# Hybrid pool and S5 layer on 8 cores: kernel banks moved into the state loop, one queue for their spreading, and a scan by tree on two engines

## The chip, the cores and the metric

The kernel runs as one program on the 8 cores of one Trainium2 chip. Each core computes 16 context tokens and 128 latent tokens of its own, and nothing is sent between cores. The metric is the device time of the slowest core in microseconds. A core has a matrix engine (TensorE, PE in the profile), a vector engine (VectorE, DVE), a scalar engine (ScalarE, ACT), GpSimd (POOL) and a queue engine (SyncE, SP), which run their own instruction streams and meet on semaphores.

## The reference, cut to what matters

The layer is applied once to a context (128 tokens) and once to latents (1024 tokens). The diagonal state-space part of it is where the change lies:

```python
def _ssm_mixer(u, p, h0):
    ...
    for d in range(2):
        rev = d == 1
        a_bar, b_bar = _discretize(...)
        bu = jnp.einsum("gnp,blgp->blgn", b_bar, uc)
        if h0 is not None:
            bu = bu.at[:, -1 if rev else 0].add(a_bar * h0[d])
        _, h = lax.associative_scan(_combine, (jnp.broadcast_to(a_bar, bu.shape), bu), reverse=rev, axis=1)
        cmat = lax.complex(...)
        y = y + jnp.real(jnp.einsum("gpn,blgn->blgp", cmat, h))
        finals.append(h[:, 0] if rev else h[:, -1])
    y = jax.nn.gelu(y.reshape(bsz, n, D_SSM))
    out = y * jax.nn.sigmoid(jnp.dot(y, p["ssm_w_glu"]))
    return out, finals

def _layer(x, cvec, p, rows, h0):
    sh1, sc1, g1, sh2, sc2, g2 = _adaln(cvec, p["w_ada"], p["b_ada"])
    h = _rmsnorm(x, p["norm_mix"]) * (1 + sc1) + sh1
    proj = jnp.dot(h, p["w_in"])
    pool_out = _pool_mixer(proj[..., :D_POOL], ...)
    ssm_out, finals = _ssm_mixer(proj[..., D_POOL:], p, h0)
    mix = jnp.dot(jnp.concatenate([pool_out, ssm_out], axis=-1), p["w_out"])
    x = x + g1 * mix
    h = _rmsnorm(x, p["norm_mlp"]) * (1 + sc2) + sh2
    f = jnp.square(jax.nn.relu(jnp.dot(h, p["w_mlp1"])))
    x = x + g2 * jnp.dot(f, p["w_mlp2"])
    return x, finals
```

There are 32 groups of 16 channels with 64 complex states each, and two directions.

## The kernel before

**Stages.** The norm and the input projection run over 9 tiles (to about 135 us in the profile). Then come the pooling windows, the state-space part (about 150 to 245 us), the GLU and the output projection, and the MLP (from about 284 us), where TensorE streams the weights.

**The state-space part.** Tokens are cut into chunks of 8 (`L`). For a group, `to_state` turns the chunk inputs into states with four matmul passes (the *state loop*, L1490: 32 groups, three PSUM banks in turn). The copies out of PSUM are made by ScalarE for the forward half of the partitions (`states_out`, L739), and for the backward half by VectorE in the first 22 groups (`N_SHARED`, L1134) and by ScalarE in the last 10 (L742). The states of the 8 cores' chunks are then *folded* in three levels (`fold_level`): GpSimd does the first 12 groups of `G_ORDER`, VectorE the other 20, in two halves of 10. The second half of VectorE needs the states of all groups. What is left is a *scan* over the 16 rows of chunks (`NR`) by a(8): VectorE does it row by row for all 32 groups, with four instructions a row (L1163 to L1167), after the ends of the context (L1151 to L1160). `own_states` copies the result into `HF` (ScalarE L785, VectorE L1174), and the matmuls L1541 turn it into outputs.

**The local part.** What a token gets from its own chunk comes by small matrices, the *kernels*: 32 of 16 x 240 (`kernel_bank`, four banks of 8 groups, 144 matmul passes each, L1471 to L1480). ScalarE copies them to `KK` (`kernels_out`, L750). Sixteen transfers (`spread_kernels`, L352, 128 KB each with pieces of 512 bytes) lay them out as `LOC`: half 0 from SyncE's queue, half 1 from SyncE's and ScalarE's. The matmuls L1531 use `LOC`, and stand ahead of L1541 in TensorE's stream, with a few matmuls that have no use but to be work (`keep_clock`, L1520) between them. GpSimd clears a column of `HF` (L606, `hf_pad`) once all of `LOC` has landed, and both `own_states` wait for that.

**The weight stream.** All weights come in units of 1 MB in a fixed order through a ring of four slots of 8 KB a partition (`RAW`, `raw`). `load_unit(n)` waits until the unit that was in the slot is used. Units 12 and 13 hold the pooling weights, 14 to 21 eight units of adaLN weights (two for each half `h` from 6 to 9, `ada_half`, L1296), 22 the GLU weights, 23 to 26 the output projection.

SyncE's stream is in the order in which it is written: one wait holds up all behind it.

## Time and profile before

| | us |
|---|---|
| median of 3 runs (422.46 to 426.94) | 425.41 |
| the profiled execution | 425.85 |
| its span on the slowest core (core 4; the cores: 415.0 to 424.1) | 424.1 |
| TensorE busy | 334.3 (79%) |
| VectorE busy | 316.2 (75%) |
| ScalarE busy | 187.1 (44%) |
| GpSimd busy | 118.1 (28%) |

The span runs from the first to the last instruction of a core. The time of the profiled execution is 1.75 us longer than the span. A share of the span is an average over stages: in the MLP TensorE has 99% and more, and between 150 and 250 us every engine has gaps.

### The profile page before, as it was taken

The page shows a single profiled execution, that of the slowest core. Times are in us where ns is not written, and L with a number is a line of the kernel's source. Part 1 is how long each engine was busy: PE and PEld are TensorE (multiplying, and loading weights), DVE is VectorE, ACT ScalarE, POOL GpSimd, SP SyncE. Part 2 cuts the span into 40 slices and gives each one's busy share as a digit, 9 for nine tenths or more (in the row PEclk, how much of TensorE's full clock was granted, in tenths as well). Part 3 has the DMA queues.
Part 4 walks back from the last instruction along what each step waited for, and adds up shares of the span by engine and source line. Part 5 has one row for each costly group of instructions (what it writes and reads, how often), then busy time and mean ns, then how long its engine had stood idle before and what let it go on. Part 6 is the DMA issues. An engine that isn't in the chain of part 4 may idle for free.

```text
span 424.1 us, 8411 instructions; the slowest of 8 cores (415.0 to 424.1 us)
## 1 busy us (share of the span) xinstructions
PE 334.3 (79%) x3442; PEld 295.5 (70%) x3442; DVE 316.2 (75%) x599; ACT 187.1 (44%) x317; POOL 118.1 (28%) x132
## 2 busy tenths in 40 slices
PE   1245958988969989876620999759999998999992
PEld 1144733876857869765520779649999998999992
DVE  5849954999996699957994638963988987757734
ACT  4114323654422528374210668523666665455421
POOL 0008548899712708997000000000000000000000
PEclk9999968999998999988665899989999999999998
DMA  8999396444200205188397425698767776777201
GB/s 222 316 327 333 110 303 193 119 180 152 98 2 3 48 7 219 15 232 210 77 221 248 144 114 178 232 300 295 277 253 267 281 255 247 252 266 274 101 2 56
DMA packets 21317, 78.75 MB, mean 186 GB/s; under 512 B 6688, under 2 KB 10912, under 8 KB 12960
## 3 DMA queue, kind: packets, MB, share of 16 engines
q1 hardware_dynamic: 19440, 77.55, 55.6%
q10 hardware_dynamic: 1840, 0.67, 0.9%
q8 instruction: 27, 0.44, 0.4%
q14 instruction: 10, 0.08, 0.1%
HBM read 75.23 MB, written 0.62 MB: 179 GB/s over the span
## 4 chain that ended last, share of the span: by engine, by line
PE 49%; DVE 26%; ACT 7%; DMA 6%; issue 6%; POOL 4%; ACTq 1%; DVEq 0%; POOLq 0%
PE psum L1558 21%; PE psum L1559 8%; DMA local<-kernels 4%; PE psum L1296 4%; PE psum L1490 3%; DVE w_lo L1031 3%; DVE square_sum L1003 3%; DVE psum L986 2%; DVE z_lo L1016 2%; DMA raw<-stream 2%; DVE to_state_t L987 1%; DVE to_state_t L988 1%; ACT w_hi L667 1%; PE psum L1520 1%; PE psum L1396 1%
## 5 line engine op out<-in xcount | busy, mean ns | idle before, releaser
L1031 DVE TENSOR_TENSOR w_lo<-raw,w_hi 128x2048 fp32r<-128x2048 f32 x37 | 84.7, 2291 | 27.5 <-ACT w_hi L667 27.5
L667 ACT ACTIVATE w_hi<-raw 128x2048 fp32r<-128x2048 f32 x37 | 70.6, 1911 | 20.5 <-PE psum L1559 20.3
L1558 PE MATMUL psum<-h_mlp,w_hi 128*128 128x288 f32 x256 | 64.4, 346 | 0.0
L1558 PE MATMUL psum<-hidden,w_hi 128*128 128x288 f32 x256 | 63.1, 341 | 1.4 <-DVE hidden L1243 1.4
L1296 PE MATMUL psum<-raw,cond 128*32 128x128 f32 x768 | 33.5, 341 | 33.2 <-DMA raw<-stream 16.4
L1559 PE MATMUL psum<-h_mlp,w_lo 128*128 128x144 f32 x256 | 59.2, 231 | 0.0
L1559 PE MATMUL psum<-hidden,w_lo 128*128 128x144 f32 x256 | 58.8, 230 | 0.0
L1296 PEld LDWEIGHTS psum<-raw,cond 128*32 128x32 f32 x768 | 27.7, 138 | 37.2 <-issue 27.4
L1559 PEld LDWEIGHTS psum<-h_mlp,w_lo 128*128 128x128 f32 x256 | 49.8, 194 | 0.0
L1558 PEld LDWEIGHTS psum<-hidden,w_hi 128*128 128x128 f32 x256 | 48.3, 188 | 1.6 <-DVE hidden L1243 1.6
L1558 PEld LDWEIGHTS psum<-h_mlp,w_hi 128*128 128x128 f32 x256 | 48.9, 191 | 0.4 <-issue 0.4
L1559 PEld LDWEIGHTS psum<-hidden,w_lo 128*128 128x128 f32 x256 | 49.0, 191 | 0.0
L1325 PE MATMUL psum<-w_in_hi,z_hi 128*128 128x512 f32 x72 | 32.2, 448 | 12.3 <-DVE proj L1025 6.5
L543 POOL TENSOR_TENSOR x<-x,scale 128x1024 f32<-128x1024 f32 x9 | 19.5, 2170 | 45.2 <-DVE scale L1039 29.3
L806 ACT ACTIVATE lo_sum<-psum 128x288 f32<-128x288 f32 x26 | 10.7, 410 | 46.0 <-PE psum L1559 46.0
L1327 PE MATMUL psum<-w_in_hi,z_lo 128*128 128x512 f32 x72 | 29.7, 413 | 0.0
L1326 PE MATMUL psum<-w_in_lo,z_hi 128*128 128x512 f32 x72 | 29.7, 413 | 0.0
L1325 PEld LDWEIGHTS psum<-w_in_hi,z_hi 128*128 128x128 f32 x72 | 14.5, 202 | 15.0 <-issue 6.8
L1191 DVE TENSOR_TENSOR gemm_sum<-lo_sum,psum 128x288 f32<-128x288 f32 x26 | 11.8, 452 | 15.6 <-ACT lo_sum L806 14.9
L1490 PE MATMUL psum<-u_chunks,to_state 128*128 128x155 f32 x128 | 19.6, 305 | 4.4 <-ACT states L742 2.7
L631 ACT ACTIVATE ada_row<-psum 128x128 f32<-128x128 f32 x12 | 3.3, 276 | 43.7 <-PE psum L1296 36.7
L739 ACT ACTIVATE states<-psum 64x256 f32<-64x256 f32 x64 | 14.7, 279 | 16.9 <-PE psum L1490 15.5
(284 smaller groups left out, 714.4 us busy)
## 6 DMA issues: line engine op xcount, KB each, us to landing
raw<-stream SPq DMA_DIRECT2D x63, 1024.0 KB, 6.3
x<-x_tiles SPq DMA_DIRECT2D x9, 512.0 KB, 9.1
raw_in<-w_in_ssm SPq DMA_DIRECT2D x2, 1024.0 KB, 20.9
local<-kernels SPq DMA_DIRECT2D x12, 128.0 KB, 5.5
x_own_sb<-x_own SPq DMA_DIRECT2D x1, 576.0 KB, 6.0
y_out<-h_mlp_full SPq DMA_DIRECT2D x2, 288.0 KB, 2.1
b_raw<-b_in SPq DMA_DIRECT2D x1, 512.0 KB, 23.8
c_signed<-c_in SPq DMA_DIRECT2D x1, 512.0 KB, 15.8
```

The source lines that it names most:

```text
L543: GP.tensor_tensor(x, x, SCL[0][:, :, cond_of(t):cond_of(t) + 1].to_broadcast([P, KB, P]), ALU.mult).then_inc(s.z, 1)
L667: S.activation(split_bufs(w)[0], raw_of(w)[:], ACT.Copy).then_inc(s.w_hi, 1)
L739: S.activation(dst[f], columns[f].rearrange("p c (r e) -> p c e r", e=L), ACT.Copy).then_inc(s.s_ev, 1)
L1003: V.tensor_reduce(SS[t % 2][:], SQ[:].rearrange("p k t -> p t k"), mybir.AxisListType.X, ALU.add).then_inc(s.sq_sum, 1)
L1031: tt(lo[:, c], raw_of(w)[:, c], hi[:, c].bitcast(F32), ALU.subtract).then_inc(s.w_lo_v, 1)
L1296: last = mm(ada_rows(h)[32 * t:32 * t + 32, :], CV[:, 4 * kh + k, :], RAW[n % RING][:, k * 512 + t * P:k * 512 + (t + 1) * P], start=(kh = ...
L1325: mm(out, sh, mh, start=first, stop=False)
L1326: mm(out, sh, ml, start=False, stop=False)
L1327: return mm(out, sl, mh, start=False, stop=last)
L1490: last = mm(PS[:, state_bank(n), c * (ULAT + UROW):(c + 1) * (ULAT + UROW)], WT[:, g, c, :], UF[:, g, UPAD:], start=(c == 0), stop=True, s ...
L1558: mm(o[:, 0:HL], hi[:, c], rows[:, k, :], start=(first and k == k0), stop=(last and k == k1 - 1), skip_group_check=True)
L1559: ins = mm(o[:, 0:OWN], lo[:, c], rows[:, k, 0:OWN], start=False, stop=(last and k == k1 - 1), skip_group_check=True)
```

## The change

- `KK` becomes two buffers. `kernels0` lies in the bytes of ring slots 0 and 1, which are free once the pooling weights are used. `kernels1` is the old place.
- Kernel bank 0 is computed after state group 2 and bank 1 after group 5; banks 2 and 3 take the place of 0 and 1 behind group 21. Behind the state loop there is none left. `kernels_out` moves with them: bank 0 after group 2, bank 1 after group 5, bank 2 after group 22, bank 3 after group 25.
- Both halves are spread by SyncE's queue, 8 transfers each. ScalarE issues none.
- As slots 0 and 1 are taken until half 0 has been spread (SyncE waits for `loc`), the adaLN units are permuted: `h` 6 is in units 14 and 15, `h` 7 in 18 and 19, `h` 8 in 16 and 17, `h` 9 in 20 and 21. `h` 6 runs after state group 8 instead of 24.
- The load of `pool_w` no longer waits for the context projection.
- The scan becomes a tree of 7 steps (`SCAN`) with four instructions each over many rows at a time. It needs powers a(16) to a(64), three squarings more (18 instructions of VectorE ahead of the pooling windows). VectorE scans its own 20 groups with temporaries and coefficients in PSUM (8 more small copies), GpSimd its own 12. `own_states` waits for both.
- GpSimd clears `win_rows0` before instead of after the last tables, at a new address.

```diff
-ADA_STATES = {24: 6, 28: 7}
+ADA_STATES = {8: 6, 28: 7}
...
+    SCAN = ((1, 2, 1, 0), (3, 4, 2, 1), (7, 8, 4, 2), (15, 16, 8, 3), (11, 16, 4, 2), (5, 4, 2, 1), (2, 2, 1, 0))
+
+    def complex_step(eng, dst, x, swapped, ar, ai, tmps, post, settled, done=None):
+
+        a = post(eng.tensor_tensor(tmps[0], x, ar, ALU.mult))
+        b = post(eng.tensor_tensor(tmps[1], swapped, ai, ALU.mult))
+        settled(a)
+        settled(post(eng.tensor_tensor(dst, dst, tmps[0], ALU.add)))
+        settled(b)
+        ins = eng.tensor_tensor(dst, dst, tmps[1], ALU.add)
+        return ins.then_inc(done, 1) if done else post(ins)
...
+    def scan_rows(eng, gs, ar, ai, tmps, post, settled, done):
+
+        ng = gs.stop - gs.start
+        for first, step, back, power in SCAN:
+            rows = slice(first, NR, step)
...
-        sp.wait_ge(s.ctx_mm, 1)
         sp.dma_start(PWS[:].rearrange("p i d -> p (i d)"), pool_w[:]).then_inc(s.pw_in, 16)
-        for n in range(FIRST_ADA3 + 2, N_UNITS):
+        for n in (18, 19):
+            load_unit(n)
+        spread_kernels(sp, 0, range(L))
+        for n in (16, 17):
+            sp.wait_ge(s.loc, 16 * L)
+            load_unit(n)
+        spread_kernels(sp, 1, range(L))
+        for n in range(FIRST_ADA3 + 6, N_UNITS):
             if n == FIRST_GLU + RING:
                 sp.wait_ge(s.fin, 1)
+                sp.wait_ge(s.fin_g, 1)
...
-            if n in KERNELS_AT:
-                half = KERNELS_AT.index(n)
-                spread_kernels(sp, half, range(half, L, half + 1))
             load_unit(n)
...
         GP.memset(HF[:, G * 2 * 19:], 0.0).then_inc(s.fold_g, 1)
+        tmps = [t[:].rearrange("p e g r -> p (e g r)") for t in TG[0:2]]
+        own = slice(G_DVE, G)
+        context_ends(GP, own, ...)
+        scan_rows(GP, own, ..., s.scan_g)
         gp.wait_ge(s.loc, 16 * 2 * L)
...
-        for b in range(2, 4):
-            kernels_out(b)
         ada_out(8)
-        spread_kernels(act, 1, range(0, L, 2))
         ada_out(9)
...
+        for i in range(3, 6):
+            squared_power(i, i == 5)
         dve.wait_ge(s.pad, 3)
...
-        for r in range(1, NR):
-            post(tt(TSM[0][:], last[:, :, :, r - 1], ar_of(3, shape), ALU.mult))
-            made = post(tt(TSM[1][:], ST[:, ::-1, L - 1, :, r - 1], AI[3][:], ALU.mult))
-            settled(made - 1)
-            then(tt(last[:, :, :, r], last[:, :, :, r], TSM[0][:], ALU.add))
-            ins = tt(last[:, :, :, r], last[:, :, :, r], TSM[1][:], ALU.add)
...
+        context_ends(V, own, ...)
+        scan_rows(V, own, ..., s.scan)
         dve.wait_ge(s.scan, 1)
+        dve.wait_ge(s.scan_g, 1)
...
             if n == CTX_AT:
                 ctx_projection()
+                kernel_bank(0)
             if n == CTX_AT + 3:
+                kernel_bank(1)
                 ctx_means()
             if n == N_SHARED - 1:
-                kernel_bank(0)
-                kernel_bank(1)
+                kernel_bank(2)
+                kernel_bank(3)
...
-        kernel_bank(2)
-        kernel_bank(3)
         states_taken(pe, G)
```

**TensorE, the state loop.** The rows L1490 (L1534 in the changed kernel) are states, two matmuls for a group; L1441 is the context projection, L1450 the context means, L1471 the first matmuls of a bank, L1296 an adaLN unit. Before, from group 0 on:

```order
L1490 MATMUL psum<-u_chunks,to_state 128x155 x6
L1441 MATMUL psum<-raw_49,z_near_ctx 32x512 x4
L1441 MATMUL psum<-raw_50,z_near_ctx 32x512 x4
L1490 MATMUL psum<-u_chunks,to_state 128x155 x6
L1450 MATMUL psum<-ctx_mats_sb,u_near_ctx 128x16 x4
L1490 MATMUL psum<-u_chunks,to_state 128x155 x32
L1471 MATMUL psum<-from_state,b_bwd 16x112 x8
L1474 MATMUL psum<-from_state,b_bar 16x112 x8
```

In the changed kernel, from the end of bank 1 on (bank 0 stands between L1481, the context projection, and the states of groups 3 to 5):

```order
L1524 MATMUL psum<-d_diag,identity 16x16 x4
L1491 MATMUL psum<-ctx_mats_sb,u_near_ctx 128x16 x4
L1534 MATMUL psum<-u_chunks,to_state 128x155 x6
L1336 MATMUL psum<-raw_51,cond 32x128 x16
L1336 MATMUL psum<-raw_52,cond 32x128 x16
L1534 MATMUL psum<-u_chunks,to_state 128x155 x26
L1515 MATMUL psum<-from_state,b_bwd 16x112 x8
L1518 MATMUL psum<-from_state,b_bar 16x112 x8
```

Two banks and the first adaLN half now stand ahead of group 9, and a pair of banks still stands behind group 21.

**SyncE's queue from `pool_w` on.** `raw_49` to `raw_52` are ring slots 0 to 3. Before:

```order
L492 DMA pool_w_sb<-pool_w 128x512
L463 DMA raw_49<-stream 128x2048
L463 DMA raw_50<-stream 128x2048
L463 DMA raw_51<-stream 128x2048
L463 DMA raw_52<-stream 128x2048
L352 DMA local<-kernels 16x16x128 x8
L463 DMA raw_49<-stream 128x2048
L463 DMA raw_50<-stream 128x2048
L352 DMA local<-kernels 16x16x128 x4
L463 DMA raw_51<-stream 128x2048
L463 DMA raw_52<-stream 128x2048
```

After:

```order
L544 DMA pool_w_sb<-pool_w 128x512
L516 DMA raw_51<-stream 128x2048
L516 DMA raw_52<-stream 128x2048
L358 DMA local<-kernels_84 16x16x128 x8
L516 DMA raw_49<-stream 128x2048
L516 DMA raw_50<-stream 128x2048
L358 DMA local<-kernels_85 16x16x128 x8
L516 DMA raw_49<-stream 128x2048
L516 DMA raw_50<-stream 128x2048
L516 DMA raw_51<-stream 128x2048
L516 DMA raw_52<-stream 128x2048
```

Slots 0 and 1 are filled once before the second spreading, not twice before it, and units 20 and 21 now come behind the whole of it.

**VectorE, the end of the fold and the scan.** Before, the last fold instruction, the context ends and the first of 15 rows:

```order
L440 TENSOR_TENSOR states<-states,psum 128x200
L1151 TENSOR_TENSOR pair_t_158<-states,a_re 128x128
L1152 TENSOR_TENSOR pair_t_159<-states,a_im 128x128
L1153 TENSOR_TENSOR states<-states,pair_t_158 128x2x32x2
L1154 TENSOR_TENSOR states<-states,pair_t_159 128x2x32x2
L1156 TENSOR_TENSOR scan_t_156<-states,a_re 128x64
L1157 TENSOR_TENSOR scan_t_157<-states,a_im 128x64
L1158 TENSOR_TENSOR ctx_second<-states,scan_t_156 128x64
L1159 TENSOR_TENSOR ctx_second<-ctx_second,scan_t_157 128x64
L1160 COPY ctx_final<-states 128x64
L1163 TENSOR_TENSOR scan_t_156<-states,a_re 128x64
```

After, the last of the context ends and the first two of the 7 steps:

```order
L430 COPY ctx_final<-states 128x2x20
L406 TENSOR_TENSOR psum<-states,psum 128x320
L407 TENSOR_TENSOR psum<-states,psum 128x320
L409 TENSOR_TENSOR states<-states,psum 128x2x20x8
L411 TENSOR_TENSOR states<-states,psum 128x2x20x8
L406 TENSOR_TENSOR psum<-states,psum 128x160
L407 TENSOR_TENSOR psum<-states,psum 128x160
L409 TENSOR_TENSOR states<-states,psum 128x2x20x4
L411 TENSOR_TENSOR states<-states,psum 128x2x20x4
```

The later steps have 80, 40, 40, 120 and 280 elements: 28 instructions in the place of 60.

## Rows read from the trace of the kernel before

**Rows 1.** The chain that ended last, core 4: start us, us, what.

```profile
186.49 3.00 PE psum L1296 x64
...
215.03 17.56 DMA local<-kernels
232.73 3.65 PE psum L1531 x64
...
240.07 3.63 PE psum L1541 x128
```

**Rows 2.** ScalarE's timeline, 176 to 245 us: start, us, line, [idle before, releaser].

```profile
176.50 0.46 ACT L739 ACTIVATE states<-psum 64x256 f32<-64x256 f32 x2 [7.14 <-PE psum L1490]
...
177.48 2.32 ACT L750 ACTIVATE kernels<-psum 16x480 f32<-16x480 f32 x4
...
232.90 1.31 ACT L785 ACTIVATE own_states<-states 64x1024 f32<-64x1024 f32 x2 [11.92 <-POOL own_states L606]
...
234.50 3.71 ACT L667 ACTIVATE w_hi<-raw 128x2048 fp32r<-128x2048 f32 x2
...
243.83 1.02 ACT L790 ACTIVATE y_rows<-psum 128x1024 f32<-128x1024 f32 x1 [4.11 <-PE psum L1541]
```

**Rows 3.** VectorE's timeline, 143 to 228 us.

```profile
143.48 0.54 DVE L1095 TENSOR_TENSOR u_near<-psum,rstd_near 128x368 f32<-128x368 f32 x1 [3.86 <-POOL win_rows L586]
...
193.40 0.25 DVE L409 TENSOR_TENSOR psum<-params,psum 128x80 f32<-128x80 f32 x1 [7.78 <-issue]
...
195.16 0.58 DVE L427 TENSOR_TENSOR psum<-states,psum 128x400 f32<-128x400 f32 x1
...
209.39 0.29 DVE L1151 TENSOR_TENSOR pair_t<-states,a_re 128x128 f32<-128x128 f32 x1
...
212.04 0.28 DVE L1163 TENSOR_TENSOR scan_t<-states,a_re 128x64 f32<-128x64 f32 x1
...
227.16 0.29 DVE L1167 TENSOR_TENSOR states<-states,scan_t 128x64 f32<-128x64 f32 x1
```

**Rows 4.** TensorE's timeline, 152 to 205 us.

```profile
157.71 1.82 PE L1490 MATMUL psum<-u_chunks,to_state 128*128 128x155 f32 x12 [1.75 <-DVE states L1134]
...
160.18 8.68 PE L1490 MATMUL psum<-u_chunks,to_state 128*128 128x155 f32 x64
168.79 0.58 PE L1471 MATMUL psum<-from_state,b_bwd 128*16 128x112 f32 x16
...
174.44 0.47 PE L1471 MATMUL psum<-from_state,b_bwd 128*16 128x112 f32 x10 [1.33 <-issue]
...
175.67 1.85 PE L1490 MATMUL psum<-u_chunks,to_state 128*128 128x155 f32 x12
...
204.47 0.18 PE L1478 MATMUL psum<-c_signed,b_bar 128*16 128x16 f32 x1 [3.46 <-issue]
```

**Rows 5.** VectorE's timeline at 20 us, first and last of 18 power instructions.

```profile
19.84 0.19 DVE L969 TENSOR_TENSOR a_re<-a_re 128x32 f32<-128x32 f32 x1
...
23.63 0.18 DVE L974 TENSOR_SCALAR a_im<-a_im 128x32 f32<-128x32 f32 x1
```

**Rows 6.** GpSimd's timeline, a fold instruction and the end of its folds.

```profile
171.43 0.59 POOL L384 TENSOR_TENSOR fold_g<-states,a_re 128x240 f32<-128x240 f32 x1
...
198.65 0.12 POOL L604 MEMSET own_states<- 128x16 f32 x1
```

**Rows 7.** SyncE's timeline: the issue of the 8 transfers of half 0.

```profile
184.17 9.47 SPq L352 DMA_DIRECT2D local<-kernels  x8
```

**Rows 8.** From issue to landing: the tile local.

```profile
DMA to landing us min/median/max: 3.3/5.6/17.6
```

**Rows 9.** The same for the tile raw, 150 to 260 us.

```profile
DMA to landing us min/median/max: 4.8/8.1/15.4
```

**Rows 10.** Windows of 5 us: busy us (count) of each engine, TensorE's granted clock, DMA share, GB/s.

```profile
230.00:235.00 5.00, 2.27 (x44) 2.30 (x48) 1.93 (x10) 2.02 (x4) 0.23 (x1) 0.50 0.10 33
235.00:240.00 5.00, 5.00 (x36) 2.42 (x28) 4.34 (x5) 4.70 (x4) 0.00 (x0) 0.85 0.24 42
```

111 lines of the change are left out of this document (69 added, 42 removed).

## Prediction, made before the changed kernel ran

> **What bounds the kernel now.** I read the chain of waits first, for the stretch that the change touches. TensorE stands still until the last piece of `local` lands: the chain has 17.56 us of transfer up to 232.6, then L1531 at 232.73 and L1541 at 240.07 [rows 1]. The second view is ScalarE's timeline. It copies `own_states` at 232.90, released by GpSimd's L606, which itself waits for the same landing. Then it splits two weight units (3.71), loads a table, and is ready from about 239.7 for L790, which runs at 243.83 after 4.11 us of idle time [rows 2]. The third view is VectorE's: its scan ends at 227.45 and its fold's second half starts at 193.40, when the last states are out [rows 3]. So the landing ends last, the scan is 5.2 us behind it, and the matmuls L1531 and `keep_clock` lie between `own_states` and L1541. Taking the landing away alone is worth no more than the scan allows. After 286 us TensorE is full, and the stage between (GLU, output projection) is a chain of splits and loads, each released by the one before, so I carry a gain at L790 to the end unchanged.
>
> **The new path.** If both spreadings come early, the path is: last states out, VectorE's second fold half, scan, `own_states`, L1541. I work it out on core 4.
>
> *Powers.* 18 instructions ran from 19.84 to 23.81, 4.0 us [rows 5]. They go where VectorE was idle for 3.86 us ahead of 143.48 [rows 3]; the wait for GpSimd's memset that filled this gap goes away. Cost +0.2 us. Without that cover it would be 4.0.
>
> *Banks 0 and 1 and `h` 6 ahead of group 9.* Two banks took from 168.79 to 175.67 with one stall of 1.33, so one takes 2.78 [rows 4]. Bank 0 starts at 155.96, in the 1.75 us in which TensorE waited for VectorE [rows 4], and ends at 158.7: it costs 1.0. Groups 3 to 5 (1.8) end at 160.5. Bank 1 is bare: 2.8. Means at 0.8, groups 6 to 8 at 1.7. The half `h` 6 has 64 passes, 3.0 us in the chain [rows 1], where TensorE's rate was low; at full rate, as L1541's 128 passes in 3.63 [rows 1], it is about 2. Then 13 groups at 8.53/16 = 0.53 each, 6.9. With the stalls of the next step (1.0 here) group 21 ends at 175.7; before it was 168.8. ScalarE's two `kernels_out` (2.32 each [rows 2]) fit beside bank 1 and `h` 6, and VectorE's first fold half, which waits for group 21, moves by 7 us into the 7.78 us of idle time behind it [rows 3]: no cost.
>
> *Stalls of TensorE's issue.* The trace has 1.33 us at 174.4, when hardly a byte moved, and 3.46 at 204.5, with weight units on the way, both marked "issue": no semaphore, no data [rows 4]. In the new order the block ends fall in bank 0 (hidden), bank 1, the means, bank 2 and bank 3. Bounds for the four: nothing, or 3.46 each, 13.8. I take 0.3 and 0.7 for the two at a time with idle DMA (below the 1.33 row, as the code between is less dense) and 1.75 each for those in banks 2 and 3, when half 0 is spread: 4.5 in all, against 1.33 before. The Trainium skill, Runtime: NRT & Kernel Launch, section Instruction fetch mechanics, says that instructions are refilled in blocks of 256 (128 passes with their weight loads, as counted here) and that this is mostly hidden. By the second half of that rule the stalls would be near 0 and the time is that of the first rival; the 1.33 and 3.46 speak against it.
>
> *Banks 2 and 3, groups 22 to 31.* 5.55 + 3.5 of stalls: 184.8. ScalarE starts 0.83 later (176.50 against 175.67 [rows 2, 4]). Before it needed 16.8 to the last state at 193.32, with 0.2 for `h` 6's row and 2.1 of idle time while TensorE did `h` 7. The row moves away, and now the copy of bank 3 (2.32) covers `h` 7: 14.5. The last states are out at 200.2, against 193.3: **+6.9**.
>
> *Scan.* Fold half 2 takes 209.39 - 193.40 = 16.0 and ends at 216.3. Context ends and 15 rows took 227.45 - 209.39 = 18.1; a row took (227.45 - 212.04)/15 = 1.03 for 64 elements an instruction [rows 3]. A tree step has the same four instructions and waits. From 64 to 400 elements an instruction grows from 0.28 to 0.58 [rows 3], 0.9 ns an element, four times a step. Steps of 320, 160, 80, 40, 40, 120 and 280 elements: 1.95 + 1.38 + 1.09 + 1.0 + 1.0 + 1.23 + 1.81 = 9.5. Bounds: 7 x 1.03 = 7.2, and 28 x 0.58 = 16.2. The small copies into PSUM 1.0, the context ends 2.3 (before 2.65 for 32 groups). Together 12.8: the scan ends at 229.1, 1.7 later than before. **The tree wins 5.3 and the banks take 6.9.**
>
> *GpSimd.* Its folds end at 198.65 [rows 6] and start 2.5 later. It has 9 + 28 new instructions; even at 0.59 each, the 240-element one [rows 6], that is 21.8 and ends at 223: hidden behind VectorE.
>
> *`own_states` to L790.* These took 1.52 (232.90 to 234.42) and end now at 230.7. ScalarE is ready for L790 5.3 later, at 236.0. L1531 and `keep_clock` are long done, so L1541 starts at once, after some 6 us without work. L1531's 64 passes took 3.65 and L1541's 128 took 3.63 [rows 1], at a granted clock of 0.50 and 1.00, and `keep_clock` between saw it rise [rows 10]. So L1541 takes 3.6 to 7.3; I take half of it slow, 5.5: 236.3. L790 at 236.4 instead of 243.83: **-7.4**.
>
> *The transfers.* Half 0 starts when units 18 and 19 are issued, behind `h` 6: about 169. Eight take 9.5 to issue [rows 7] and land 5.6 later [rows 8]: 184. Units 16 and 17 land 8.1 later [rows 9], at 193, before `h` 8 needs them (201). Half 1 waits for bank 3's copy (194) and ends its issue at 204. Units 20 and 21 come behind it: 213. Then `h` 9, its turn, the pooling matmuls, L1531 and `keep_clock` end at about 225, 5.7 before `own_states`. ScalarE's share of the issue (7 us before) is gone from its stream, and nothing behind it was late for it. The loads of `pool_w` and the clearing of `win_rows0` are hidden.
>
> *Sum.* Core 4 loses 7.4 us of its span: 424.1 to 416.7, with 1.75 around it 418.4. The profiled execution lay 0.4 above the median. Another core could become the slowest (their stalls differ), for which I add nothing. **Predicted 418.0.**
>
> **Rivals.**
> 1. *No stalls.* If the blocks arrive in time, 4.5 us less: 413.5. For it: block ends in core 4's bank 0 left no mark before. Against: 1.33 with idle DMA. The section named above belongs here.
> 2. *The scan is the wall.* The tree reads with large strides and its coefficients from PSUM, which no row before shows. At 28 x 0.58 it takes 6.7 more: 424.7, no measurable change. So would stalls of 3.46 at all four block ends (+9.3, less when VectorE's slack is used). Against: the fold runs on the same tensors at the prices used.
> 3. *Units 20 and 21 late.* They are issued only after `h` 8 and the second spreading. At the longest landing, 15.4 [rows 9], L1541 starts at 232.5 instead of 230.7, but right behind other matmuls at full clock: 418 to 421. Little lost.
> 4. *Slower: three transfers in a row.* Half 0 must land before 16 and 17 start, `h` 8 must run before 20 and 21 start, and L1531 stands behind `h` 9. Before, no unit waited for `local`. With 17.6 and twice 15.4 (the longest of rows 8 and 9) instead of 5.6, 8.1 and 8.1, the pooling matmuls and L1531 end some 17 us or more later and L1541 starts past 243: 428 to 431. It decides on the path from 6 us of extra delay in sum, and loses from 15. Against: SyncE's queue holds far less at 170 to 190 than at 215, when four units were queued with the last of `local`.
>
> **How the numbers follow.** The forecast (415 to 421) has 0.56, rival 1 0.14, rival 2 0.17, rival 3 0.07, rival 4 0.06. 1% is 4.25 us, about what a measurement of this kernel can tell from no change. Faster by more (below 421.2): forecast, rivals 1 and 3, 0.77; within 1%: 0.17; slower 0.06. The range leaves out rival 4 and the far ends of 1 and 2: 412.5 to 423.0.
>
> **What the changed profile would show.** Powers between 139.6 and 143.7 on VectorE and windows starting there; the fold's second half at about 200; "issue" stops in banks 2 and 3 of 1 to 3.5 us each; the scan in 12 to 14 us; GpSimd's scan ended before VectorE's; L1541 released by `own_states` and no longer by `local`; 7 us earlier at L790 and at the first MLP matmul. The prediction is wrong if the last states come later than 205, if L1531 still waits for `local` or `h` 9 for its unit beyond 225, if a tree step costs twice the row step on average, or if the stage from 250 to 286 gives the gain back by a load that was not released earlier.

## The result, and the profile after

The changed kernel takes 429.31 us (median of 20 runs, 425.95 to 437.94), the kernel before 426.31 (20 runs). The ratio is 1.0064, with a 95% interval of 1.004 to 1.0088: slower by 0.6%, or 2.7 us, where 418.0 was forecast. The ratio leaves out slow executions, in which the cores of a die show a lower granted clock. The time is outside the range given, on its far side. The profiled execution took 425.95, the least of the 20, with a span of 424.1 on core 7.

One execution each is not enough to see where so small a difference comes from, since the cores of one execution lie up to 10 us apart. So I take marks on all eight cores, count them from the start of the large `rstd_near` reciprocal on VectorE (L1086 before, L1148 after), which lies just ahead of the first thing that changed, and average over the cores. `Y2` is ScalarE's copy of the outputs of L1541 (L790 before), the end of the stretch that the change touches:

| us after the reciprocal's start | before | after | change | forecast change |
|---|---|---|---|---|
| windows start on VectorE (L1095 / L1157) | 7.8 | 12.3 | +4.5 | +0.2 |
| VectorE's first copy of states | 21.5 | 25.6 | +4.1 | +0.2 |
| ScalarE's backward copy of group 22 (L742 / L802) | 40.9 | 57.8 | +16.9 | +9.1 |
| last state out | 57.4 | 71.9 | +14.5 | +6.9 |
| local matmuls start (L1531 / L1575) | 95.0 | 91.7 | -3.3 | |
| `own_states` starts on ScalarE | 95.1 | 99.8 | +4.7 | -3.7 |
| `Y2` starts (L790 / L848) | 106.2 | 106.8 | +0.6 | -7.4 |

(The forecasts are those for core 4: for group 22 it is 184.8 + 0.83 against 176.50, for `own_states` a start at 229.2, where the scan ends, against 232.90.) The wait for `local` is gone, and the part from the last state on is 13.9 us shorter, where 14.3 were forecast. All of that gain and a little more was lost before it. The loss up to group 22 exceeds the forecast in two pieces: some 4 us before the first state, and nearly 4 more between there and group 22. Behind `Y2` nothing changed: from there to the end of the span the cores took 180.1 us before and 180.2 after, on average.

**First piece.** VectorE of the changed kernel (core 7), the powers and the first window:

```profile
139.90 0.93 DVE L1027 TENSOR_TENSOR a_re<-a_re 128x32 f32<-128x32 f32 x1
140.86 1.10 DVE L1028 TENSOR_TENSOR a_im<-a_im 128x32 f32<-128x32 f32 x1
142.00 0.19 DVE L1029 TENSOR_TENSOR a_re<-a_re,a_im 128x32 f32<-128x32 f32 x1
142.22 1.16 DVE L1030 TENSOR_TENSOR a_im<-a_re,a_im 128x32 f32<-128x32 f32 x1
143.41 1.05 DVE L1031 TENSOR_SCALAR a_im<-a_im 128x32 f32<-128x32 f32 x1
144.50 0.97 DVE L1032 TENSOR_SCALAR a_im<-a_im 128x32 f32<-128x32 f32 x1
145.50 0.19 DVE L1027 TENSOR_TENSOR a_re<-a_re 128x32 f32<-128x32 f32 x1
...
148.05 0.53 DVE L1157 TENSOR_TENSOR u_near<-psum,rstd_near 128x368 f32<-128x368 f32 x1
```

and GpSimd beside it:

```profile
139.52 1.25 POOL L591 TENSOR_TENSOR table_tmp_g<-c_signed,pow_from 128x512 f32<-128x512 f32 x1
140.85 1.06 POOL L592 TENSOR_TENSOR from_state<-c_signed,pow_from 128x512 f32<-128x512 f32 x1
141.99 1.34 POOL L593 TENSOR_TENSOR from_state<-from_state,table_tmp_g 128x512 f32<-128x512 f32 x1
143.39 1.03 POOL L644 COPY b_bwd<-b_bar 64x1024 f32<-64x1024 f32 x1
144.49 0.94 POOL L646 MEMSET b_bwd<- 64x1024 f32 x1
145.49 0.95 POOL L648 MEMSET b_bar<- 64x1024 f32 x1
```

The instructions are those of [rows 5], which took 0.19 each. Five of the first six took 0.93 to 1.16. Each started a hundredth after the start of a GpSimd instruction or later during one, and ended within 0.1 us of that one's end or the next one's start. The sixth, L1029, also started a hundredth after the start of a GpSimd product, and took 0.19. On each of the eight cores five of the eighteen took 0.89 to 1.32, not everywhere the same five; why some slip through is open. From 145.50 on the products take 0.19 again, beside a memset. The eighteen took 8.2 us instead of 4.0 (8.0 to 8.2 over the cores).

**Second piece.** TensorE of the changed kernel, core 7, from the states of groups 3 to 5 to those of 22 on:

```profile
161.98 3.44 PE L1534 MATMUL psum<-u_chunks,to_state 128*128 128x155 f32 x12 [2.58 <-DVE states L1198]
165.35 0.95 PE L1515 MATMUL psum<-from_state,b_bwd 128*16 128x112 f32 x16
...
180.66 0.58 PE L1515 MATMUL psum<-from_state,b_bwd 128*16 128x112 f32 x16
...
186.34 0.21 PE L1522 MATMUL psum<-c_signed,b_bar 128*16 128x16 f32 x2 [3.28 <-issue]
...
191.72 0.21 PE L1522 MATMUL psum<-c_signed,b_bar 128*16 128x16 f32 x2 [1.15 <-issue]
...
192.23 3.92 PE L1534 MATMUL psum<-u_chunks,to_state 128*128 128x155 f32 x16
```

The windows of the same core (busy us of PE, PEld, DVE, ACT, POOL; granted clock; DMA share; GB/s):

```profile
160.00:165.00 5.00, 3.02 (x12) 3.05 (x12) 3.62 (x19) 2.64 (x8) 0.00 (x0) 0.63 0.01 2
165.00:170.00 5.00, 5.00 (x155) 4.36 (x154) 0.54 (x2) 1.25 (x4) 3.75 (x10) 0.69 0.01 3
...
180.00:185.00 5.00, 3.06 (x131) 2.72 (x129) 4.83 (x18) 1.10 (x6) 4.92 (x12) 1.00 1.17 139
185.00:190.00 5.00, 3.66 (x119) 3.28 (x123) 4.97 (x11) 0.00 (x0) 4.84 (x12) 0.52 0.71 98
```

Banks 2 and 3 ran from 180.66 to 192.23, 11.6 us, where I had 9.05. Two "issue" stops, in which TensorE waits for nothing that the profile shows, make 4.4 of it here, and this core has the shortest first one: over the eight cores the stops in these banks sum to 4.4 to 7.7, mean 5.4. Then the clock: where TensorE waited 2.58 us for VectorE, whose copies were late with the windows, the granted clock fell to 0.63 and 0.69 and three groups took 3.44 instead of the 1.82 of [rows 4]. Core 7 lost most by it: between 160 and 165 us five other cores stood at 0.63 to 0.93 and two at 1.00. It fell again behind the stop, to 0.52 (bank 3's first row took 0.95 where bank 2's took 0.58). The next question is why a stop of one and the same code is 5 us long here and was 1.33 and 3.46 in [rows 4].

**What came as forecast.** The chain of the changed kernel, core 7, around the end of the stretch, then VectorE's scan and TensorE's last steps:

```profile
237.50 0.21 ACT own_states L843
...
243.06 1.03 ACT y_rows L848
```

```profile
208.34 0.18 DVE L1203 COPY psum<-a_re 128x20 f32<-128x20 f32 x1 [10.85 <-issue]
...
226.78 0.49 DVE L406 TENSOR_TENSOR psum<-states,psum 128x320 f32<-128x320 f32 x1
...
235.64 0.45 DVE L411 TENSOR_TENSOR states<-states,psum 128x280 f32<-128x280 f32 x1
```

```profile
223.46 1.93 PE L1336 MATMUL psum<-raw,cond 128*32 128x128 f32 x32 [1.64 <-DMA raw<-stream]
...
228.43 2.47 PE L1575 MATMUL psum<-local,u_chunks 128*32 128x128 f32 x64
230.84 3.70 PE L1564 MATMUL psum<-u_chunks,ones 128*128 128x512 f32 x8
237.76 3.70 PE L1585 MATMUL psum<-from_state,own_states 128*32 128x128 f32 x128 [3.23 <-ACT own_states L843]
```

The tree took 226.78 to 236.09, 9.3 us (9.5 forecast), `own_states` now follows it, and `Y2` follows 6.9 us later (7.2 forecast, 229.2 to 236.4). `L1585` ran at full clock (3.70). The loads of `h` 9 came at 219.9 and 223.5 and left 3.2 us of slack: the third rival's delay, which here was not yet binding.

### The profile page after: what moved, and what is told of

Its sections match the earlier page's. It is cut to its first block and busy times, and to the rows that moved or that the text cites. A ratio compares the mean times of both kernels' runs of the same rounds, so it can differ in the third digit from the quotient of the medians.

```text
span 424.1 us, 8459 instructions; the slowest of 8 cores (414.2 to 424.1 us)
## 1 busy us (share of the span) xinstructions
PE 341.7 (81%) x3442; PEld 301.6 (71%) x3442; DVE 318.2 (75%) x593; ACT 186.6 (44%) x317; POOL 130.1 (31%) x169
## 5 line engine op out<-in xcount | busy, mean ns | idle before, releaser
L1336 PE MATMUL psum<-raw,cond 128*32 128x128 f32 x768 | 34.7, 349 | 40.2 <-DMA raw<-stream 23.2
L1365 PE MATMUL psum<-w_in_hi,z_hi 128*128 128x512 f32 x72 | 32.2, 447 | 12.2 <-DVE proj L1087 6.4
L600 POOL TENSOR_TENSOR x<-x,scale 128x1024 f32<-128x1024 f32 x9 | 19.4, 2160 | 45.3 <-DVE scale L1101 29.5
L1534 PE MATMUL psum<-u_chunks,to_state 128*128 128x155 f32 x128 | 23.6, 345 | 5.5 <-DVE states L1198 2.6
L1534 PEld LDWEIGHTS psum<-u_chunks,to_state 128*128 128x128 f32 x128 | 21.2, 225 | 7.0 <-issue 3.8
L1365 PEld LDWEIGHTS psum<-w_in_hi,z_hi 128*128 128x128 f32 x72 | 14.5, 202 | 14.9 <-issue 6.8
```

Of the source, the lines that this page charges most:

```text
L600: GP.tensor_tensor(x, x, SCL[0][:, :, cond_of(t):cond_of(t) + 1].to_broadcast([P, KB, P]), ALU.mult).then_inc(s.z, 1)
L1336: last = mm(ada_rows(h)[32 * t:32 * t + 32, :], CV[:, 4 * kh + k, :], RAW[n % RING][:, k * 512 + t * P:k * 512 + (t + 1) * P], start=(kh = ...
L1365: mm(out, sh, mh, start=first, stop=False)
L1534: last = mm(PS[:, state_bank(n), c * (ULAT + UROW):(c + 1) * (ULAT + UROW)], WT[:, g, c, :], UF[:, g, UPAD:], start=(c == 0), stop=True, s ...
```

## The experiments

All ratios are to the kernel before, in runs beside it on one chip, with 95% intervals. The marks are means over eight cores, in us after the reciprocal's start. Behind `Y2` all programs are the same; one figure there needs a word. In several experiments the granted clock of most cores stood at 0.81 from about 230 to 335 us, where before it was 1.00. It came on some chips and not on others, and adds some 10 us (shown under "Do the two losses add up?"). The ratios of x5 to x8, x13 and x16 to x18 carry it, while the kernel before beside them mostly did not have it, so no verdict here rests on them. So the table also gives the mean span of the cores whose clock over the whole run was above 0.9, and how many core runs those were. Where they are few, they lean to the fast side (the same kernel gave 415.4 from 15 of them and 417.1 from 88).

The zero of the marks is itself not the same everywhere. TensorE's last projection matmul, which no kernel here moves, ends 0.76 us before the reciprocal starts where the powers stand late. Where they stand early (next section), VectorE comes to the reciprocal later: by 0.9 us on most cores, and by some 5.7 to 6.8 on ten of the 88 cores traced, where GpSimd had started by then and the powers took 7.4 to 8.5 us after all. The column "zero" says how much later it is, on average over the cores. It has to be added to each mark of the row when kernels with early and late powers are compared. Between two executions of one kernel the marks of `Y2` then still differ by up to 2.3 us. In the expectations, "the high frequency part" is the stretch up to `Y2`.

| kernel | zero | windows | group 22 | last state | local mm | own | `Y2` | ratio | mean span above 0.9 |
|---|---|---|---|---|---|---|---|---|---|
| before | 0 | 7.8 | 40.9 | 57.4 | 95.0 | 95.1 | 106.2 | 1 | 418.4 to 419.6 |
| after | 0 | 12.3 | 57.8 | 71.9 | 91.7 | 99.8 | 106.8 | 1.0064 | 421.0 (153) |
| x9_after_again | 0 | 12.2 | 58.5 | 72.6 | 91.8 | 100.5 | 107.6 | 1.0071 [1.003, 1.011] | 421.4 (96) |
| x1_powers_early | 0.9 | 6.3 | 54.1 | 68.2 | 88.0 | 96.1 | 103.3 | 0.9937 [0.990, 0.998] | 417.9 (94) |
| x2_kernels_only | 0 | 7.1 | 54.2 | 68.3 | 88.2 | 102.5 | 109.9 | 1.0083 [1.005, 1.012] | 423.6 (92) |
| x3_tree_only | 0 | 12.2 | 47.6 | 64.7 | 100.3 | 100.8 | 111.9 | 1.0145 [1.011, 1.019] | 425.5 (42) |
| x4_banks_late | 2.1 | 5.5 | 39.5 | 61.8 | 85.1 | 89.8 | 96.7 | 0.9819 [0.978, 0.986] | 411.7 (48) |
| x10_late_again | 0.9 | 6.3 | 39.4 | 61.2 | 84.0 | 89.1 | 96.0 | 0.9801 [0.975, 0.985] | 411.6 (48) |
| x18_late_third | 1.5 | 5.9 | 40.1 | 62.1 | 85.5 | 90.0 | 97.7 | 1.0009 [0.997, 1.005] | 411.4 (12) |
| x5_hold_spread | 1.6 | 5.9 | 47.6 | 61.7 | 89.7 | 91.4 | 101.2 | 1.0107 [1.007, 1.014] | 415.1 (18) |
| x6_quads_apart | 1.5 | 5.9 | 39.4 | 60.9 | 91.3 | 92.4 | 103.4 | 1.014 [1.009, 1.019] | 416.3 (16) |
| x7_late_and_hold | 0.9 | 6.3 | 39.9 | 56.1 | 91.3 | 92.5 | 103.3 | 1.0142 [1.008, 1.020] | 415.4 (15) |
| x11_hold_again | 1.5 | 5.9 | 39.8 | 55.9 | 91.0 | 92.2 | 101.5 | 0.9934 [0.991, 0.996] | 417.1 (88) |
| x8_late_only | 0 | 12.2 | 44.6 | 67.1 | 90.6 | 95.0 | 102.7 | 1.0104 [1.007, 1.014] | 414.9 (16) |
| x16_late_only_again | 0 | 12.3 | 45.3 | 66.8 | 90.1 | 94.7 | 102.2 | 1.014 [1.010, 1.018] | 415.3 (14) |
| x17_late_only_third | 0 | 12.3 | 44.8 | 66.4 | 89.7 | 94.3 | 101.9 | 1.0105 [1.008, 1.014] | 414.8 (10) |
| x12_bank2_first | 2.1 | 5.5 | 43.5 | 57.6 | 85.8 | 87.8 | 96.4 | 0.9831 [0.977, 0.989] | 411.7 (48) |
| x15_kernels_on_vector | 1.5 | 5.9 | 43.3 | 57.1 | 90.4 | 92.4 | 100.7 | 0.9899 [0.987, 0.993] | 416.2 (52) |
| x13_gpsimd_held | 0 | 7.1 | 58.9 | 73.0 | 92.2 | 100.9 | 107.9 | 1.0177 [1.012, 1.024] | 422.4 (18) |

### The powers

x1_powers_early, the eighteen instructions ahead of VectorE's last projection eviction:

```diff
@@ project_out(t), VectorE
             dve.wait_ge(s.rinv, t + 1)
+            if t == TILES - 1:
+                for i in range(3, 6):
+                    squared_power(i, i == 5)
             dve.wait_ge(s.pj_mm, t + 1)
@@ ahead of the windows
-        for i in range(3, 6):
-            squared_power(i, i == 5)
         dve.wait_ge(s.pad, 3)
```

> The changed kernel with one edit: the eighteen power instructions on VectorE stand before its last projection eviction, where it waits for the matmuls and GpSimd is idle, and no longer beside GpSimd's context layout. Theory A (two engines reading SBUF hold each other up: in the changed kernel five of the first six power instructions took 0.93 to 1.16 us instead of 0.19, each ending as a GpSimd instruction ended): the powers take about 4.0 us in their new place, the windows start 3.5 to 4.5 us earlier than in the changed kernel against the start of the rsqrt's reciprocal, the last state leaves 4 to 6 us earlier, and the time falls by 3 to 5 us, to some 424 to 426. Theory B (the squarings are slow for what they are, wherever they stand, for instance in a first use of their code or their shapes): the eighteen still take about 8 us, the last projection eviction is late by 4 to 5, and the time stays within 1 us of the changed kernel. Theory C (the powers are late but nothing hangs on them, since ScalarE's eviction of states is the wall): powers 4.0 us, last state less than 2 us earlier, time the same.

Theory A: the windows start 6.0 us earlier than in the changed kernel after the reciprocal, and 5.1 with the zero's 0.9 taken off. The last state leaves 3.7 (2.8) earlier, under A's 4 to 6, in part because the stops in the two banks are longer here (by 1.3 us on average). At the end the mean spans differ by 3.3 us (421.2 and 417.9); the ratio falls from 1.0064 to 0.9937, or 5.4 us, with some 2 us of uncertainty either way. VectorE of this kernel (core 7), first and last of the eighteen, then GpSimd, which starts as they end:

```profile
131.41 0.19 DVE L1027 TENSOR_TENSOR a_re<-a_re 128x32 f32<-128x32 f32 x1
...
134.77 0.19 DVE L1030 TENSOR_TENSOR a_im<-a_re,a_im 128x32 f32<-128x32 f32 x1
134.99 0.33 DVE L1031 TENSOR_SCALAR a_im<-a_im 128x32 f32<-128x32 f32 x1
135.35 0.25 DVE L1032 TENSOR_SCALAR a_im<-a_im 128x32 f32<-128x32 f32 x1
```

```profile
135.54 1.05 POOL L591 TENSOR_TENSOR table_tmp_g<-c_signed,pow_from 128x512 f32<-128x512 f32 x1
```

They took 4.2 us, on all eight cores. But their new place differs in two ways from the old one, so two more kernels were run. x13_gpsimd_held leaves them where they were and makes GpSimd wait:

```diff
@@ GpSimd
+        gp.wait_ge(s.a_pow, 2)
         for q in range(6, 8):
             from_im(q)
```

> The changed kernel with the powers left where it has them and one wait added on GpSimd: its last six table products and what follows them stand back until the powers are done. What slows the powers is told from where they stand. Theory A (GpSimd's instructions, which read SBUF, hold them up): the eighteen powers take 0.19 us each and 4.0 us in all instead of 8.2, at the same place of the program; the windows start 8 us after the reciprocal instead of 12.3 (4.0 less), unless the reciprocal and the edge product beside them move too; GpSimd's six products and three copies follow and end some 8 us later than in the changed kernel, close to the first kernel bank. The state loop then starts 3 to 4 us earlier and the time falls by 2 to 4 us, to a ratio of 0.997 to 1.002. Theory B (the place behind the large reciprocal is slow in itself): the powers still take 8 us. Theory C (held up GpSimd makes bank 0 wait for its tables): powers 4.0 us, but TensorE waits for GpSimd ahead of bank 0 and the time is as in the changed kernel or longer.

The powers took 0.19 each at the old place (136.50 to 140.4 on core 4), so the place is not what slows them. Yet `Y2` comes no earlier (107.9): what is held up is now the windows, which meet the same GpSimd instructions. VectorE and GpSimd of this kernel, core 4:

```profile
140.45 0.54 DVE L1158 TENSOR_TENSOR u_near<-psum,rstd_near 128x368 f32<-128x368 f32 x1
...
148.39 1.08 DVE L1171 TENSOR_TENSOR win_rows<-win_cols 128x192 f32<-128x192 f32 x1
149.50 0.29 DVE L1171 TENSOR_TENSOR win_cols<-win_rows 128x128 f32<-128x128 f32 x1
```

```profile
148.18 1.08 POOL L645 COPY b_bwd<-b_bar 64x1024 f32<-64x1024 f32 x1
149.31 0.94 POOL L647 MEMSET b_bwd<- 64x1024 f32 x1
```

A sum of 128x192 took 1.08 (it ended 0.2 us after the copy), and the next, of 128x128, 0.29 beside a memset, and the first copy of states came at 26.3 instead of 25.6. The gain of 5 us at the windows' start was given back before the first window was done. Theory A was right on the instructions, wrong that the time would follow. The last kernel here, x14_probe, measures the cost by itself:

```diff
@@ VectorE, ahead of the first window (base: x1_powers_early)
+            if order == 0:
+                probe = WS[0][:, 0:2].rearrange("p c r -> p (c r)")
+                for _ in range(4):
+                    then(tt(probe, PS[:, POOL_BANKS[i], 0:32], AR[1][:], ALU.mult))
+                    then(tt(probe, AR[2][:], AR[1][:], ALU.mult))
```

> The kernel with the powers early (x1_powers_early), with eight products of 128x32 elements added on VectorE ahead of the first window, beside GpSimd's last table product, copy and memset; their result is used by nothing. They alternate: one input in PSUM and one in SBUF, then both in SBUF. It measures the disputed cost by itself. Theory A (only an instruction with two SBUF inputs is held up): the four with a PSUM input take about 0.2 us each, the four with two SBUF inputs end as a GpSimd instruction ends, 0.5 to 1.3 us each while GpSimd multiplies or copies. Theory B (any VectorE instruction beside GpSimd is held up): both kinds take as long as each other, 0.5 us or more. Theory C (GpSimd does not matter): all eight 0.2 us.

VectorE and GpSimd (core 7):

```profile
143.29 0.19 DVE L1163 TENSOR_TENSOR win_cols<-psum,a_re 128x32 f32<-128x32 f32 x1 [2.87 <-PE psum L1476]
143.52 0.36 DVE L1164 TENSOR_TENSOR win_cols<-a_re 128x32 f32<-128x32 f32 x1
143.91 0.19 DVE L1163 TENSOR_TENSOR win_cols<-psum,a_re 128x32 f32<-128x32 f32 x1
144.13 0.83 DVE L1164 TENSOR_TENSOR win_cols<-a_re 128x32 f32<-128x32 f32 x1
...
145.23 0.19 DVE L1164 TENSOR_TENSOR win_cols<-a_re 128x32 f32<-128x32 f32 x1
```

```profile
142.55 1.27 POOL L593 TENSOR_TENSOR from_state<-from_state,table_tmp_g 128x512 f32<-128x512 f32 x1
143.89 1.03 POOL L644 COPY b_bwd<-b_bar 64x1024 f32<-64x1024 f32 x1
144.98 0.94 POOL L646 MEMSET b_bwd<- 64x1024 f32 x1
```

With an input in PSUM 0.19 beside anything; with both in SBUF, until GpSimd's product ends (0.36), until its copy ends (0.83), and 0.19 beside the memset, which reads nothing. That is theory A in each of the rows, and so on seven cores; on core 2 GpSimd was at its memsets by then, and all eight took 0.19. The one-input steps differ: L1032 took 0.97 in the changed kernel beside the memset L646, and the copy of 128x224 in x13_gpsimd_held 0.91 beside the memset L649 (0.28 in x1_powers_early), so a memset does hold those. The Trainium skill, SBUF — State Buffer, section Who interferes with whom, has just these two rules: a VectorE instruction with two SBUF inputs waits for a GpSimd instruction that reads SBUF, not for one that only writes, and one in a two-port mode waits for any; the one that is held waits for the whole of the other. The rows agree, at 0.93 to 1.16 us for an instruction of 0.19, but for those that slipped through at 0.19.

### The two banks in a row

x5_hold_spread starts from x1_powers_early and holds the first eight spreading transfers back:

```diff
@@ SP
+        sp.wait_ge(s.kk_mm, 4)
         spread_kernels(sp, 0, range(L))
```

> The kernel with the powers early (x1_powers_early), with one wait added on SP: the first eight spreading transfers stand back until the fourth bank's matmuls are done, so that banks 2 and 3 run while no spreading is under way. Where the time in those two banks goes is open: in x1_powers_early TensorE stands still in the second of them for 4.8 to 7.8 us (mean 6.3 over the eight cores) with nothing to wait for in the profile, and on the slowest core one 16 KB transfer of the instruction queue lands at 182, inside the stall from 178.05 to 185.60, amid small spreading packets that fill the DMA engines from 177 to 185. Theory A (the block of instructions comes late because it queues behind the spreading): the stall shrinks to under 2 us on every core, banks 2 and 3 together take 9 to 11 us, and the last state leaves 4 to 6 us earlier than in x1_powers_early, at 62 to 64 us after the reciprocal instead of 68.2; the time falls by 3 to 5 us, unless the later spreading takes it back. Theory B (TensorE runs through blocks of instructions faster than they can come, whatever the DMA engines do): the stall stays at 5 us or more, and the last state where it is. Theory C (the two raw transfers issued just before do it, not the spreading): the stall shrinks only by half.

The stops in banks 2 and 3 fell from a sum of 4.8 to 9.0 us a core (mean 6.7) in x1_powers_early to 0.9 to 2.5 (mean 1.6), and the last state left 6.5 us earlier (5.8 with the zeros). Theory A. (The two raw transfers stood where they were, so C falls.) TensorE of x1_powers_early and then of x5_hold_spread at the same matmul:

```profile
185.60 0.21 PE L1523 MATMUL psum<-c_signed,b_bar 128*16 128x16 f32 x2 [7.55 <-issue]
```

```profile
178.87 0.19 PE L1524 MATMUL psum<-c_signed,b_bar 128*16 128x16 f32 x2 [1.00 <-issue]
```

The DMA queues of x1_powers_early in that stop, from 182 to 183 us (packets, MB, share of 16 engines); from 178 to 182 and from 183 to 186 there was q1 alone:

```profile
q1 hardware_dynamic: 211, 0.10, 97.2%
q8 instruction: 1, 0.02, 7.5%
```

The q8 transfer began at 182.80 and ended at 184.01, and TensorE went on at 185.60. It is so in every stop of these banks, on all eight cores of the changed kernel, x1_powers_early, x4_banks_late and x5_hold_spread: TensorE goes on 1.3 to 1.9 us after the end of a q8 transfer. So a block of TensorE's instructions that falls among spreading packets of under 2 KB arrives late, and TensorE is out of code. (The Trainium skill, Runtime: NRT & Kernel Launch, section Instruction fetch mechanics, has it that such fetches are mostly hidden. In these two banks that holds for none of the eight cores here, and nearly for x7_late_and_hold below, with no stop above 0.5.) The total did not follow (`Y2` at 101.2, 2.1 earlier than x1_powers_early, 1.4 with the zeros): the spreading that was held comes later, and the local matmuls wait for what stands behind it.

x6_quads_apart instead cuts banks 2 and 3 into halves of 72 matmuls behind groups 23, 25, 27 and 29, with all eight evictions behind the last state:

```diff
@@ TensorE, state loop
-            if n == N_SHARED - 1:
-                kernel_bank(2)
-                kernel_bank(3)
+            if n in (23, 25, 27, 29):
+                i = (23, 25, 27, 29).index(n)
+                kernel_bank(2 + i // 2, range(i % 2, i % 2 + 1))
```

> The kernel with the powers early, with banks 2 and 3 cut into their four halves of 64 matmuls and put behind state groups 23, 25, 27 and 29, and their eight evictions on ScalarE behind the last state. The spreading stays as it is. Theory A (the stall comes from 128 matmuls in a row being done before the next block of instructions is there): two state groups of 1.5 us each between the halves give the block time, the stall falls under 2 us; ScalarE bounds the loop and the last state leaves at 52 to 56 us after the reciprocal instead of 61.8 (banks late) and 68.2 (powers early); own states start at about 82 to 86, or where the second spreading lands if that is later; total 408 to 416. Theory B (the block is late by 5 to 7 us wherever TensorE asks for it amid the spreading, since the state groups need instructions too): the last state leaves at 57 to 60, total 414 to 419. Theory C (the second spreading, whose kernels now leave ScalarE last, becomes the wall): last state as under A, but the local matmuls still start at 84 or later and the total is 415 or more.

The first stop was 1.9 to 4.4 us, so the groups between gave some of the time back, not all: nearer to B. The last state at 60.9, but the local matmuls at 91.3: C as well, as the kernels left ScalarE last.

### Banks 2 and 3 where ScalarE bounds the loop

x4_banks_late has the powers early, and:

```diff
@@ TensorE, state loop
-            if n == N_SHARED - 1:
-                kernel_bank(2)
-                kernel_bank(3)
+            if n in (24, 27):
+                kernel_bank(2 + (24, 27).index(n))
@@ ScalarE: kernels_out(2), (3) behind groups 25 and 29; h 7 behind group 29
```

> The changed kernel with the powers early as in the first kernel of this call, and banks 2 and 3 put behind state groups 24 and 27 (evicted after groups 25 and 29) instead of behind the sixth group, the second half column behind group 29. There ScalarE bounds the state loop and TensorE waits for it. Theory A (the two banks in a row in the part of the loop that TensorE bounds are what pushes the last state by 9 us): the last state leaves at about 57 to 61 us after the reciprocal instead of 71.9, own states start at about 86 to 90 instead of 99.8, and the time falls by 6 to 14 us to 414 to 422. Theory B (the late transfers and the last local matmuls are a wall right behind, since in the changed kernel they had some 3 us of slack): last state early as under A, but the high frequency part starts only 3 to 4 us earlier than in the changed kernel and the total is 421 to 425. Theory C (the evictions of the two banks cost ScalarE in its bound part what they cost before): last state only 0 to 3 us earlier than in the first kernel, total 424 to 427.

The last state left at 61.8 (with a stop of 3.2 to 6.5 us still in bank 2), own states at 89.8, `Y2` at 96.7. With the zero's 2.1 that is 8.0 us earlier than in the changed kernel and 7.4 earlier than before, and the medians say the same (418.56 against 426.19). The ratio was 0.982, and 0.980 again in x10_late_again. With x12_bank2_first below, from which it can't be told apart, it is the fastest of these kernels, 1.9% below the kernel before on those two chips. Theory A, with the last state just behind its 57 to 61.

x7_late_and_hold is this one with the spreading held as in x5_hold_spread:

> The kernel with banks 2 and 3 late (x4_banks_late), with the first spreading held on SP until the fourth bank's matmuls are done. Theory A (the 3 to 6.5 us stall in bank 2 comes from the spreading under way): no stall over 2 us, last state at 55 to 57 us after the reciprocal instead of 61.8; both spreadings (11.7 and 9.2 us of issue) and the raw pair between them follow from about 187 on and end at about 212 to 216, so that the local matmuls start at 80 to 85; total 412 to 417. Theory B (the held spreading is then the wall): last state early as under A, but the local matmuls wait for it past 90 and the total is 420 to 426. Theory C (the stall does not hang on the spreading): last state still at 60 to 63, total 419 or more.

No stop above 0.5 us on any core, last state at 56.1. This is ScalarE's own pace, 5.7 us better than x4_banks_late; and again the local matmuls come at 91 instead of 85. TensorE of its second run, x11_hold_again (core 5), shows what they wait for: the last units of `h` 9, which SP issues behind both spreadings.

```profile
221.46 1.93 PE L1338 MATMUL psum<-raw,cond 128*32 128x128 f32 x32 [8.70 <-DMA raw<-stream]
```

So B, with this correction: the wall is not the spreading's landing but the loads queued behind it. x12_bank2_first does not hold the spreading but puts bank 2 ahead of it (behind the tenth group), bank 3 behind group 27, and bank 3's eviction behind the last state. x15_kernels_on_vector gives both evictions to VectorE between its two folds:

> The kernel with the powers early, with bank 2 behind the tenth state group (before the small packets of the first spreading begin at about 176), its eviction behind group 24, bank 3 behind group 27 and its eviction behind the last state; the spreading is not held. Bank 2 costs TensorE some 2.3 us in the stretch that it bounds, without a stall. Theory A (only the second run of 128 matmuls amid the small packets of the spreading stalls): no stall above 2 us, last state at 55 to 59 us after the reciprocal instead of 61.8, own states start at 84 to 88, the local matmuls at 83 to 87; the high frequency part's end is 1.5 to 4 us earlier than in x4_banks_late, and the time 414 to 417 where that one takes 418.6. Theory B (bank 3 now takes the stall on itself, since the packets are still under way): last state 59 to 62, time as x4_banks_late within 1 us. Theory C (the second spreading, whose last kernels leave ScalarE after the states, is the wall): last state as under A, local matmuls at 88 or later, time 418 to 422.

> The kernel of x12_bank2_first with the eight evictions of banks 2 and 3 on VectorE, between its first and its second fold, where it waits for the last states; ScalarE then evicts states alone. Theory A (the last state and the second spreading are the two walls, and both hang on ScalarE's evictions of kernels): the last state leaves at 54 to 56 us after the reciprocal instead of 57.6, the second spreading starts 3 us earlier, the local matmuls start at 81 to 84, own states at 83 to 86 instead of 87.8, and the time is 412 to 416, a ratio of 0.970 to 0.977. Theory B (VectorE's copies, 0.5 to 0.6 us each and 4.5 us in all, push its second fold): last state as under A, own states at 86 to 88, ratio 0.980. Theory C (the transfers that follow the second spreading, and with them the last half columns, become the wall): local matmuls at 85 or later behind the wait for a raw transfer, ratio 0.980 to 0.985.

x12: last state at 57.6, own states at 87.8, 2.0 earlier than x4_banks_late and 1.3 earlier than its repeat, but the local matmuls at 85.8, and `Y2` at 96.4 like x4_banks_late: A for the states, C for the time (0.983). x15: VectorE comes to the evictions only when its first fold is done, the second spreading is issued at 196.7 (core 1), and `h` 9's units land at 214: last state 57.1, local matmuls 90.4, ratio 0.990. Theory C, at a price above its 0.980 to 0.985. In these kernels the local matmuls wait for the loads that stand late in SP's queue, and no longer for the state loop.

### One part of the change alone

x2_kernels_only has the banks, slots and queue of the changed kernel without tree and powers; x3_tree_only has tree and powers on the banks and queues of before.

> The changed kernel without the tree scan: the row by row scan of the kernel before stands on VectorE for all groups, with no powers and no context ends; the banks, the ring slots and the single spreading queue stay as changed. It tells what the tree is worth net of its powers. Theory A (powers late by port contention, tree good for 5 to 6 us after the states): windows start at the time of the kernel before (4.5 us earlier than in the changed kernel), last state about 5 us earlier, scan some 18 us instead of 12 to 13, so that own states start at about the changed kernel's time: between 1 us earlier and 2 us later; total 428 to 431. Theory B (the two banks inside the state loop cost it everything): the last state is still 10 us or more later than in the kernel before, the total is 430 or more. Theory C (the tree's power steps are the whole loss): total 422 to 425, faster than the kernel before.

> The kernel before with the tree scan and its powers alone: banks 2 and 3, the ring slots and the two spreading queues stand as in the kernel before. Theory A (the local matmuls are bound by the spreading of the kernels, not by the scan): powers and their contention push the windows and the states by about 4.5 us, the local matmuls start at about 95 to 99 us after the reciprocal as before, own states start earlier than they do and wait for nothing, and the time is 425 to 429: the tree alone brings nothing. Theory B (the scan is the wall in the kernel before too): own states start 5 us less 4.5 earlier, that is within 1 us of the kernel before, and the total within 1 us of it, with the local matmuls ending their wait on VectorE's scan. Theory C (the powers' delay is made up in the state loop, where TensorE and ScalarE have slack): total 420 to 423.

x2 and x1_powers_early are alike up to the last state (68.3 and 68.2). Then one takes 34.2 us to own states and the other 27.9: the tree is worth 6.3 us, and `Y2` comes 6.6 earlier with it (5.7 with the zero). x2's total is A's, 1.0083. x3 is worse than any theory had it, 1.0145. Windows 4.4 later as in A, but its local matmuls come 5.3 later than before, since the states are late and bank 3's kernels with them, and own states have to wait for them. Each half of the change alone loses against the kernel before; a gain came only with both, and with the powers out of GpSimd's way.

### Do the two losses add up?

> The changed kernel with banks 2 and 3 late and nothing else: the powers stay beside GpSimd. With the changed kernel (1.006 of the kernel before), x1_powers_early (0.994) and x4_banks_late (0.982) it closes a square. Theory A (two separate losses that add): windows at 12.3 us after the reciprocal, last state 4 to 5 us later than in x4_banks_late, at 65 to 67, time 4 to 6 us over x4_banks_late, ratio 0.993 to 0.996. Theory B (the powers' delay is hidden once the state loop has slack on TensorE, since ScalarE then bounds it): last state within 2 us of x4_banks_late, ratio 0.982 to 0.987. Theory C (either edit alone brings all that can be had, the next wall is near): ratio 0.988 to 0.992 with the h9 chain or the spreading ending the wait of the local matmuls.

> The very kernel of x8_late_only (the changed kernel with banks 2 and 3 late, the powers beside GpSimd), which ran where the granted clock stood at 0.81 in the hundred microseconds behind the high frequency part. The marks before that stage are known: last state 67.1, own states 95.0, high frequency part out 102.7 us after the reciprocal, against 71.9, 99.8 and 106.8 in the changed kernel and 61.2 to 61.8, 89.1 to 89.8 and 96.0 to 96.7 with both edits. Theory A (the marks carry to the end when the clock is 1.00 there): ratio 0.994 to 0.998, so that the two edits, 1.3 per cent for the powers and about 1.1 per cent for the banks, add up to the 2.5 per cent of both. Theory B (the clock stage belongs to this order of the banks): 0.87 and 1.010 again.

> The very kernel of x8_late_only and x16_late_only_again (the changed kernel with banks 2 and 3 late, the powers beside GpSimd), beside the kernel with both edits on one chip. Twice it ran with a granted clock of 0.81 from some 230 to 335 us and took 1.010 and 1.014 of the kernel before, though its high frequency part was out 3 to 5 us earlier than the changed kernel's. Theory A (the 0.81 comes on some chips, to most orders of this work but not to the kernel before): if this chip is one of the others, its clock is 0.92 over the run, its ratio 0.994 to 0.998, and the square of the two edits closes; if it is such a chip, 0.87 to 0.88 and 1.010 to 1.014 a third time. Theory B (it belongs to this order of the banks with late powers on any chip): 0.87 to 0.88 and 1.010 or more, whatever the next kernel shows.

> The changed kernel unchanged, beside the next three on one chip. In the last four experiments the granted clock stood at 0.81 from some 230 to 330 us on most cores and not at 1.00 as in the four before them, while the kernel before, on that same chip, kept its 0.92 over the whole run; they ran on another chip than the four before them. Theory A (the 0.81 belongs to that chip and comes with any kernel whose load is a little other than the kernel before's): if this lands on that chip the changed kernel's clock is 0.87 to 0.88 over the run too and it is 1 per cent slower than its 1.006. Theory B (the 0.81 comes from what those four kernels do): the changed kernel keeps 0.92 and 1.003 to 1.009.

> The very kernel of x4_banks_late, on the chip of the other three of this call. Theory A (the 0.81 belongs to the chip): on that chip its clock is 0.87 to 0.88 over the run and its time 427 to 432 instead of 418.6, although the last state still leaves at about 62 us after the reciprocal; on the first chip it is 417 to 421 again. Theory B (it belongs to the kernels): 417 to 421 and 0.92 wherever it runs.

> The very kernel of x7_late_and_hold. The last state leaves at 55 to 57 us after the reciprocal with no stall above 0.5 us and the local matmuls start at 88 to 94, as before, whichever chip it is. Theory A (the 0.81 belongs to the chip): on the first chip its clock is 0.91 to 0.93, the high frequency part ends at 103 against 106.8 in the changed kernel, and the time is 421 to 424. Theory B (the 0.81 belongs to the kernel): 0.87 again and 430.

> The very kernel of x4_banks_late and x10_late_again (both edits), beside the one before it on the same chip. Last state at 61 to 62, high frequency part out at 96 to 97 us after the reciprocal. Theory A: on a chip where the kernel before it in this call shows 0.92 this one does too and takes 0.978 to 0.984; where that one shows 0.81 behind the high frequency part this one shows it as well and takes 427 to 431. Theory B (the 0.81 spares this kernel, as it spared x15_kernels_on_vector on a chip where two others had it): 0.92 and 0.978 to 0.984 on any chip.

By the marks of `Y2`: changed kernel 106.8 and 107.6; powers early 103.3; banks late 102.7, 102.2, 101.9; both 96.7, 96.0, 97.7. With the zeros the means are 107.2, 104.2, 102.3 and 98.3: one alone brings 3.0 and 4.9, both together 8.9. They add up, within what one kernel's executions differ by. The mean spans above clock 0.9 say the same: 421.2, 417.9, 415.0 (few cores), 411.6. The kernel with late banks alone never ran without the 0.81 clock on most cores (1.010, 1.014, 1.011), so its ratio as such is open.

That clock: x4_banks_late and its repeat, 0.982 and 0.980 on chips 1 and 4, took 1.0009 on chip 13 as x18_late_third, beside x17_late_only_third. The marks of `Y2` are the same to 1.7 us (2.3 with the zeros). What differs are the cores' clocks behind `Y2`, and in one execution of x18_late_third some have it and others not. Its core 0, then its core 2 (columns as above):

```profile
300.00:310.00 10.00, 10.00 (x73) 10.00 (x73) 8.19 (x10) 5.26 (x7) 0.00 (x0) 0.81 0.69 240
```

```profile
300.00:310.00 10.00, 10.00 (x83) 10.00 (x83) 8.98 (x9) 5.79 (x9) 0.00 (x0) 1.00 0.73 247
```

In 10 us one core did 73 matmuls and the other 83. Cores of that run above 0.9 had a mean span of 411.4, the others 421.9. It came behind `Y2` on most cores on chips 0, 13 and 15 and not on 1 and 4 (there are 12 core runs below 0.9 in the changed orders on those two, on one to three cores of an execution). The kernel of x7_late_and_hold shows it best: most cores had it on chip 0, and none below 0.9 on chip 4, as x11_hold_again, with a ratio of 0.993. On chips 0, 13 and 15 the kernel before was spared nearly always (16 of 136 core runs on chip 13, none of 88 on 15), and x15_kernels_on_vector mostly (4 of 56 on chip 15). What sets it off is open. Theory A of x17 and x18 fits what was seen; of the two theories B, that of x18 (this kernel is spared on any chip) is refuted, and that of x17 is not, as that kernel never ran on chip 1 or 4.

## Why the prediction was wrong, step by step

- **The bound before.** Right: with the landing gone, own states wait for the scan, and L1531 no longer for `local`.
- **Powers, +0.2.** This step of the prediction failed first: +4.5 at the windows. I took 0.19 each from [rows 5], which ran with no GpSimd work beside them, and put them where "VectorE was idle for 3.86 us"; the row of that idle time itself names GpSimd at work [rows 3]. The price of an instruction has to come from a row with the same neighbours. The bound I gave, 4.0 without cover, was not the upper bound: 8.2 was measured. x13_gpsimd_held and x14_probe show the mechanism, and x1_powers_early shows what hung on it.
- **Banks 0 and 1.** Bank 0 was covered, and neither bank had an "issue" stop on any core, where 1.0 in all was forecast for them and the means. But the late copies made TensorE wait 2.58 us, and the clock fell ahead of groups 3 to 5 and bank 1: about 1.6 and 0.9 us more on core 7. I had no term for a clock loss in the state loop; it follows from the powers: in x1_powers_early all eight cores stood at 1.00 from 160 to 170 us, and bank 1 took 2.6.
- **Stalls, 3.5 in banks 2 and 3.** This term failed too. The mechanism was right, the size not: 4.4 to 7.7, mean 5.4. I set 1.75 under the upper bound of 3.46 each, and that bound was itself too low: the first stop alone was up to 6.8. The trace of the kernel before had more than the two rows that I took: core 4 stops for another 3.07 us at 197.7, and core 1 for 4.24 at 199.1. I had noted that half 0 is spread at that time and did not weigh it. x5_hold_spread shows that this is what makes the stop long.
- **Groups 22 to 31, 14.5.** Right: 14.1 from the backward copy of group 22, 14.6 from the copy half a microsecond before it, where the forecast starts.
- **Fold and scan, 29.0 from last state to own states.** Right: 27.9. The tree's strides and PSUM coefficients cost nothing extra.
- **`own_states` to `Y2`, 7.2.** Right: 7.0, though L1541's half-slow 5.5 was 3.7, and ScalarE's splits ended last.
- **Transfers.** `h` 9's units were forecast for 213 and came at 219.9 and 223.5 on core 7; the slack of the local part, forecast at 5.7, was 3.2. They became the wall only in the faster versions.
- **Sum.** The last state was forecast at +6.9 and came at +14.5: 3.9 from the powers, the rest from stalls and clock. That is the miss of 8 us at `Y2`, and it carried to the end. One sign of being wrong that the prediction named is met: the last states came later than 205 (208.3 on core 7). The medians are off by more, 429.3 against 418.0; the other 3 us are not placed, as the profiled execution was the fastest of its kernel.

None of the four rivals was the case as a whole. The time lies in the range of the fourth, 428 to 431, but by chance: it put the loss into transfers, which were not binding. The second names longer stops, and one of its four came (bank 2), not the slow scan. Losses ahead of the loop were left out altogether.

## What to carry to other kernels

Price a short VectorE instruction with two SBUF inputs by what GpSimd does at that moment: up to one whole GpSimd instruction each. Moving GpSimd's work, or the short instructions, only helps if the two don't meet again elsewhere: GpSimd's start varies from core to core. Put dense runs of tiny matmuls (128 and more in a row) where few small DMA packets are under way, or where TensorE has slack; the same work moved from one part of a loop to another was worth 5 us here. When a change pays on one path and loses ahead of it, try its parts in other places before dropping it: the changed kernel is at 1.006, with two moves at 0.98 on two chips of three.

## What the runs showed of the hardware that was not expected

- TensorE stood still for 4.8 to 7.8 us (x1_powers_early) for one 16 KB transfer of the instruction queue behind the spreading, and 0.2 to 1.9 where that was held back.
- The granted clock of 0.81, between the two levels of 0.50 and 1.00 (1.2 and 2.4 GHz). In x11_hold_again, where no stop interrupts the two banks, it stood at 0.81 in them too (core 5, on a chip that did not show it behind `Y2`), and a row of 16 matmuls that took 0.57 to 0.58 at 1.00 took 0.65:

```profile
175.00:180.00 5.00, 4.92 (x156) 4.49 (x156) 4.83 (x16) 2.96 (x14) 4.92 (x11) 0.81 0.10 39
180.00:185.00 5.00, 5.00 (x158) 4.67 (x157) 4.96 (x11) 4.22 (x13) 4.84 (x14) 0.81 0.03 7
```

- Behind `Y2` it costs 10.5 us in the cores that have it (411.4 and 421.9), more than both moves together brought.
